# Scale half of the modulation weights first, the shift added later, and the last attention periods reordered

### Which function is being tuned?

```python
# per sample: h = layer_norm(x)*g + b for 2048 tokens of 1024, hc the same for 256 context tokens
shift, scale, gate = split(silu(c) @ w_ada + b_ada, 3)
p = (h * (1 + scale) + shift) @ w_in              # 1024 -> 2464
q_a, kv_a, k_r, z_a, x_m, o_m, z_m = split(p, SPLITS)
xc = silu(dwconv3(x_m)); q = headwise(xc, w_mq); k = headwise(xc, w_mk); v = headwise(x_m, w_mv)
g = concat([q, k, v]) @ w_gate + b_gate           # mLSTM gates
h_f, h_b = mlstm(q, k, v, g), mlstm reversed      # 4 heads of 128, state from the context tokens
att = softmax((qn kn' + qr kr') * 96**-0.5) v     # 8 heads, 2048 queries x 2304 keys
y = concat([att * silu(z_a), mix(h_f + h_b, o_m, xc) * silu(z_m)]) @ w_out
out = layer_norm(2**0.25 * h + gate * y) * ln_g + ln_b
```

### What does the change do?

The weights of the shift are no longer loaded with those of the scale, but in two transfers behind the loads of x. Blocks 0 to 2 (EARLY) are multiplied by the scale only and projected; the product of the shift with the projection weights (`bx`) is made later and added to xmT, and the shift itself is added to uT for the later stage. Pairs 5 to 8 get scale and shift in ScalarE's gathering, one activation per 128-row chunk. The lists of steps of all engines in the front are written anew. In the last period of attention the mix of the last chunk comes after part of the output projection, and the evictions of output halves come earlier from period 4 on.

```diff
-    groups = [("w", 0, i) for i in range(3)] + [("wgc", 0, 0), ("wqk", 0, 0), ("ada", 0, 0)]
-    for j in range(6):
-        if j < 5:
-            groups += [("x", j, f) for f in range(4)]
-        if j >= 1:
-            groups += [("c", j - 1, f) for f in range(4)]
-            groups += [("v", j - 1, f) for f in range(ntile(j - 1))]
-        if j == 1 or j >= 3:
-            i = 0 if j == 1 else j - 2
-            groups.append(("g", i, 0))
-            groups += [("k", i, f) for f in range(ntile(i))]
-    groups += [("g", 4, 0)] + [("k", 4, f) for f in range(4)] + [("gate", 0, 0)]
+    EARLY = (0, 1, 2)
+
+    def all_of(kind, j):
+        n = {"x": 4, "c": 4, "g": 1}.get(kind) or ntile(j)
+        return [(kind, j, f) for f in range(n)]
+
+    groups = [("w", 0, i) for i in range(3)] + [("wgc", 0, 0), ("wqk", 0, 0), ("scale", 0, 0)]
+    groups += all_of("x", 0) + all_of("x", 1) + all_of("x", 2) + [("shift", 0, 0), ("bx", 0, 0)]
+    for kind, j in (("c", 0), ("v", 0), ("c", 1), ("v", 1), ("g", 0), ("k", 0), ("x", 3), ("c", 2), ("v", 2), ("g", 1), ("k", 1),
+                    ("x", 4), ("c", 3), ("v", 3), ("g", 2), ("k", 2), ("c", 4), ("v", 4), ("g", 3), ("k", 3), ("g", 4), ("k", 4)):
+        groups += all_of(kind, j)
+    groups.append(("gate", 0, 0))
...
-            e.wait_ge(d_wxm[1], 16)
...
-                eng.dma_start(out=wadab[:, 2 * c:2 * c + 2, :], in_=wada_v[:, 2 * c:2 * c + 2, 0:2048]).then_inc(d_wada[c], 16)
+                eng.dma_start(out=wadab[:, 2 * c:2 * c + 2, 1024:2048], in_=wada_v[:, 2 * c:2 * c + 2, 1024:2048]).then_inc(d_wada[c], 16)
...
+            e.wait_ge(d_xt[3], 32)
+            for c in range(2):
+                eng.dma_start(out=wadab[:, 4 * c:4 * c + 4, 0:1024], in_=wada_v[:, 4 * c:4 * c + 4, 0:1024]).then_inc(d_wada[6], 16)
             normalise(5)
...
-                e.wait_ge(v_uT, 5)
+                e.wait_ge(v_fu, len(EARLY))
...
-                e.wait_ge(v_uT, j + 1)
+                if j in EARLY:
+                    e.wait_ge(v_uT, j + 1)
+                else:
+                    e.wait_ge(a_uT, halves(j)[-1] + 1)
...
+                e.wait_ge(v_fx, min(nxt, EARLY[-1]) + 1)
...
+            def ada_half(kind, col, ready):
+                bk = bank(kind, 0, 0)
+                e.wait_ge(a_scc, 1)
+                for c in range(4):
+                    e.wait_ge(d_wada[ready[c][0]], ready[c][1])
+                    for n in range(8):
+                        for k in range(2):
+                            m = eng.matmul(bk[:, c * 16 + 2 * n:c * 16 + 2 * n + 2], lhsT=wadab[:, 2 * c + k, col + n * 128:col + n * 128 + 128],
+                                           rhs=scc[:, 2 * c + k, :], start=(k == 0), stop=(k == 1))
+                m.then_inc(t_ring, 1)
+
+            ada_half("scale", 1024, ((0, 16), (1, 16), (2, 16), (3, 16)))
             project(0)
             project(1)
+            transposes(3)
+            transposes(4)
+            project(2)
+            ada_half("shift", 0, ((6, 32),) * 4)
+            bk = bank("bx", 0, 0)
+            e.wait_ge(v_AB, 5)
+            for f in range(4):
+                for k in range(8):
+                    m = eng.matmul(bk[:, 2 * f:2 * f + 2], lhsT=wxm[:, k, f * 128:(f + 1) * 128], rhs=Bb[:, k, :], start=(k == 0), stop=(k == 7))
+            m.then_inc(t_ring, 1)
             conv(0)
             tokens("v", 0)
-            transposes(3)
+            conv(1)
+            transposes(5)
+            tokens("v", 1)
             gates(0)
             tokens("k", 0)
-            transposes(4)
-            for j in range(2, 5):
-                project(j)
-                conv(j - 1)
-                tokens("v", j - 1)
-                if j >= 3:
-                    gates(j - 2)
-                    tokens("k", j - 2)
+            transposes(6)
+            project(3)
+            conv(2)
+            transposes(7)
+            tokens("v", 2)
+            gates(1)
+            tokens("k", 1)
+            transposes(8)
+            project(4)
+            conv(3)
+            tokens("v", 3)
+            gates(2)
+            tokens("k", 2)
             conv(4)
...
+                if i >= 5:
+                    e.wait_ge(v_AB, 4)
+                    for c in range(8):
+                        e.wait_ge(t_tr, 2 * i + 1 + c // 4)
+                        m = eng.activation(out=uT[:, c, i * 256:(i + 1) * 256], in_=ps_t[i % 2][c // 4][:, c % 4, :], func=AF.Identity,
+                                           scale=AB[:, 0, 0, c:c + 1], bias=AB[:, 0, 1, c:c + 1])
+                    m.then_inc(a_uT, 1)
+                    return
...
             x_features(0)
+            rstd(3, 4, 6)
             x_features(1)
-            rstd(3, 5, 6)
+            rstd(4, 5, 8)
+            gather(3)
+            gather(4)
+            x_features(2)
             c_features(0)
             v_tokens(0)
-            gather(3)
+            c_features(1)
+            gather(5)
+            v_tokens(1)
             k_tokens(0)
-            gather(4)
-            for j in range(2, 7):
-                if j < 5:
-                    x_features(j)
-                if j < 6:
-                    c_features(j - 1)
-                    v_tokens(j - 1)
-                if j >= 3:
-                    k_tokens(j - 2)
+            gather(6)
+            x_features(3)
+            c_features(2)
+            gather(7)
+            v_tokens(2)
+            k_tokens(1)
+            gather(8)
+            x_features(4)
+            c_features(3)
+            v_tokens(3)
+            k_tokens(2)
+            c_features(4)
+            v_tokens(4)
+            k_tokens(3)
+            k_tokens(4)
...
-                                          scalar1=AB[:, jj, 0, c:c + 1], scalar2=AB[:, jj, 1, c:c + 1],
-                                          op0=ALU.mult, op1=ALU.add)
+                                          scalar1=AB[:, jj, 0, c:c + 1], scalar2=None, op0=ALU.mult)
                 m.then_inc(v_uT, 1)
+
+            def shift_u(j):
+                jj = 1 if j == 0 else 0
+                t0, N = BLOCKS[j]
+                for c in range(8):
+                    m = eng.tensor_scalar(out=uT[:, c, t0:t0 + N], in0=uT[:, c, t0:t0 + N],
+                                          scalar1=AB[:, jj, 1, c:c + 1], scalar2=None, op0=ALU.add)
+                m.then_inc(v_fu, 1)
+
+            def shift_x(j):
+                jj = 1 if j == 0 else 0
+                t0, N, c0 = xcols(j)
+                for f in range(4):
+                    if f % 2 == 0:
+                        e.wait_ge(a_ring, free_at[gno["x", j, f]][1])
+                    m = eng.tensor_scalar(out=xmT[:, f, c0:c0 + N], in0=xmT[:, f, c0:c0 + N],
+                                          scalar1=bxs[:, f, jj:jj + 1], scalar2=None, op0=ALU.add)
+                m.then_inc(v_fx, 1)
...
             x_feature(0, 1)
+            statistics(3)
             x_feature(0, 3)
+            normalise(3)
             x_feature(1, 1)
-            statistics(3)
             statistics(4)
+            normalise(4)
             x_feature(1, 3)
-            normalise(3)
-            normalise(4)
+            modulate(2)
+            x_feature(2, 1)
+            x_feature(2, 3)
+            ada_sum("shift", 0, 3)
+            e.wait_ge(v_ring, v_at["shift", 0, 0])
+            eng.tensor_tensor(out=AB[:, :, 1, :], in0=AB[:, :, 1, :], in1=ada[:, 0:8, :].rearrange("p c b -> p b c"),
+                              op=ALU.add).then_inc(v_AB, 1)
+            e.wait_ge(v_AB, 4)
+            eng.tensor_copy(out=Bb[:].rearrange("p c b -> p b c"), in_=AB[:, :, 1, :]).then_inc(v_AB, 1)
+            bk = done("bx", 0, 0)
+            eng.tensor_copy(out=bxs[:], in_=bk[:, 0:8].rearrange("p (f b) -> p f b", b=2)).then_inc(v_ring, 1)
+            e.wait_ge(v_ring, v_at["bx", 0, 0])
+            for j in EARLY:
+                shift_x(j)
             v_tokens(0)
+            statistics(5)
+            v_tokens(1)
             gate_rows(0)
             k_tokens(0)
-            statistics(5)
-            modulate(2)
             statistics(6)
-            for j in range(2, 7):
-                for f in (1, 3):
-                    if j < 5:
-                        x_feature(j, f)
-                    if j < 3:
-                        statistics(7 + f // 2)
-                if j < 4:
-                    modulate(j + 1)
-                if j < 6:
-                    v_tokens(j - 1)
-                if j >= 3:
-                    gate_rows(j - 2)
-                    k_tokens(j - 2)
-                if j == 6:
-                    bk = done("gate", 0, 0)
-                    eng.tensor_tensor(out=ada[:, 16:24, :], in0=bk[:, 0:16].rearrange("p (n b) -> p n b", b=2),
-                                      in1=vecs[:, V_BADA + 16:V_BADA + 24].unsqueeze(2).to_broadcast([128, 8, 2]),
-                                      op=ALU.add).then_inc(v_ring, 1)
+            x_feature(3, 1)
+            statistics(7)
```

(83 more changed lines are left out.)

### What does the profiler show before the change?

How to read it: one execution, slowest core, us unless ns; L and a number is a source line. 1 busy time by engine, 2 the same in 40 slices (tenths; PEclk the granted TensorE clock), 3 DMA queues, 4 the chain that set the end, 5 groups by cost and what they waited for, 6 DMA issues and landing times. The chain is left out here.

```text
span 632.7 us, 16268 instructions; the slowest of 8 cores (625.7 to 632.7 us)
## 1 busy us (share of the span) xinstructions
PE 528.6 (84%) x5413; PEld 319.3 (50%) x5503; DVE 432.4 (68%) x1165; ACT 439.4 (69%) x641; POOL 301.4 (48%) x317
## 2 busy tenths in 40 slices
PE   0338599977887999999989898999999999999893
PEld 0235345553443555555556565555655555555441
DVE  2755864335786765777877866678777777777767
ACT  2121555543665555566589999999999999999752
POOL 5000366933443543221111557776667767667414
PEclk9968799978998999999999999999999999999898
DMA  8996588279000934000048323201242232211004
GB/s 173 209 157 201 161 162 131 103 55 67 16 2 1 148 24 68 3 1 1 3 94 183 77 71 103 67 35 44 93 135 70 68 102 68 68 40 64 27 9 166
DMA packets 40592, 51.68 MB, mean 82 GB/s; under 512 B 9952, under 2 KB 31456, under 8 KB 40384
## 3 DMA queue, kind: packets, MB, share of 16 engines
q1 hardware_dynamic: 24640, 36.51, 20.4%
q0 software_dynamic: 15872, 14.14, 17.5%
HBM read 50.90 MB, written 10.49 MB: 97 GB/s over the span
## 5 line engine op out<-in xcount | busy, mean ns | idle before, releaser
L1724 ACT ACTIVATE PT<-pair 128x1024 bf16<-128x1024 f32 x245 | 236.5, 1043 | 9.8 <-PE pair L1652 7.8
L1652 PE MATMUL pair<-Qh,Kn 128*128 128x512 bf16 x406 | 123.1, 379 | 5.2 <-ACT PT L1724 2.2
L1668 PEld LDWEIGHTS pair<-VA,PT 128*128 128x128 bf16 x1960 | 87.8, 98 | 45.7 <-issue 1.7
L1668 PE MATMUL pair<-VA,PT 128*128 128x65 bf16 x1960 | 95.9, 193 | 0.4 <-DVE tri_f L1794 0.4
L1676 PE MATMUL pair<-wout,ycatT 128*128 128x512 bf16 x235 | 66.8, 382 | 6.7 <-ACT PT L1724 1.9
L809 POOL TENSOR_TENSOR Vw<-Vtm,wt 128x516 bf16<-128x516 bf16 x36 | 38.5, 1074 | 69.7 <-PE pair L961 65.3
L1039 ACT ACTIVATE Cs<-Cst,Et 128x129 bf16<-128x129 f32 x128 | 40.8, 393 | 12.7 <-DVE Cst L1144 12.7
L1724 ACT ACTIVATE wkv<-pair 128x1024 bf16<-128x1024 f32 x43 | 45.3, 1054 | 1.3 <-PE pair L1652 0.7
L337 PE MATMUL pair<-uT,rope 128*128 128x512 bf16 (+1 forms) x156 | 36.1, 396 | 11.6 <-DVE uT L546 11.1
L1652 PE MATMUL pair<-Qh,Kh 128*128 128x512 bf16 x134 | 40.6, 378 | 3.6 <-ACT PT L1724 1.7
L1652 PEld LDWEIGHTS pair<-Qh,Kn 128*128 128x128 bf16 x432 | 32.4, 97 | 21.7 <-issue 6.2
(11 more groups left out here) (268 smaller groups left out, 1176.7 us busy)
## 6 DMA issues: line engine op xcount, KB each, us to landing
ycatT<-w_ada POOLq DMA_DIRECT2D x6, 1024.0 KB, 21.2
extra<-x SPq DMA_DIRECT2D x6, 512.0 KB, 9.6
Kh<-x SPq DMA_DIRECT2D x6, 512.0 KB, 9.6
out<-uT SPq DMA_DIRECT2D x12, 256.0 KB, 2.6
uT<-x SPq DMA_DIRECT2D x10, 256.0 KB, 3.4
out<-xcT SPq DMA_DIRECT2D x10, 256.0 KB, 2.5
qnT<-x SPq DMA_DIRECT2D x4, 512.0 KB, 6.2
WBb<-w_in POOLq DMA_DIRECT2D x2, 1024.0 KB, 18.7
```

What stands on the lines that cost most here:

```text
L1652: m = eng.matmul(SC[pair_no(g)][:, 512 * k:512 * k + 512], lhsT=KA[hp][a][:, kt * 128:kt * 128 + 128], rhs=Qh[a][:], start=True, stop=True)
L1668: m = eng.matmul(ACC[:, t, 0:65], lhsT=PT[slot_no(g)][:, k, 128 * t:128 * t + 128], rhs=VA[:, kt, 2 * hp + a, 0:65], start=(kt == 0 and t ...
L1724: eng.activation(out=PT[slot_no(g)].rearrange("p k t -> p (k t)"), in_=SC[pair_no(g)][:], func=AF.Exp, scale=ATT_SCALE).then_inc(a_exp, 1)
```

### How long did it take before?

| | |
|---|---|
| median of 3 runs | 638.45 us (634.63 to 640.08) |
| profiled execution, its own time | 634.24 us |
| span of its slowest core | 632.7 us (cores 625.7 to 632.7) |
| TensorE matmul busy | 528.6 us, 84% |
| ScalarE busy | 439.4 us, 69% |
| VectorE busy | 432.4 us, 68% |
| GpSimd busy | 301.4 us, 48% |
| granted TensorE clock, 40 to 60 us | 0.68 |
| granted TensorE clock, 80 to 120 us | 0.99 to 1.00 |

### What happened to the run time?

New time over old: 1.0853, so slower.

The changed kernel takes 691.88 us (median of 4 runs) against 639.27 us for the kernel before beside it; the ratio is 1.0853, 95% interval 1.0802 to 1.0903. The medians include a disturbed execution or two, which the ratio leaves out. On the 638.45 us of before that is 693 us: 8.5% slower, a little above the predicted range.

The account below looks back on a forecast made before the run. The prediction took the front to be bound by what TensorE waits for: 638.4 us plus 44 for a later front, minus 3 at the end, gives 679 us, range 658 to 692, with 0.88 on slower by over 1%.

Parts of the forecast that it names:

- Scale half first, 5 to 6 us won: Front: half the modulation weights loaded first, so the first projection starts near 42 us instead of 47.47, 5 to 6 won.
- Block 2 projected at about 72 us: Front: block 2 follows the earlier first projection and ends at about 72 us, where before it ended near 86.
- TensorE waits for the chain of statistics, normalisation, transposes and gathering: Front: TensorE waits 10 to 11 us before project(3) and project(4) each, some 5 before transposes(5), 2 before transposes(7).
- K block 2 done near 152 us: Front: after the chain waits, the transposes of K block 2 end near 152 us, where they ended at 120.5.
- The residual tiles, 23.4 us of GpSimd's work, behind the shift: Front's end: residual tiles, hidden before, wait for shift_u(2) until 156 us, end near 179, hold all engines until about 181.
- 50 us late; I take 44, since some chains will overlap: Next stage's start: 50 us late by the serial terms, 44 taken as likeliest because some chains will overlap.
- The late periods, 3 us won: Kernel's end: the mix moved behind three outputs removes a 1.9 us TensorE wait and ScalarE gaps, 3 us won.
- The way to the other side, statistics in VectorE's gaps: Front: statistics done early in VectorE's gaps, residual tiles cost nothing, front 6 us early, 629 us; over 1% faster 0.07.

### Why was the prediction right about the sign and too small?

The main cause of the outcome: the change serialised the front. From token pair 5 on, VectorE's list puts each pair's statistics behind evictions of what TensorE does just before it needs that pair. And GpSimd's residual tiles wait for the last addition of the shift to uT. Moving the statistics alone took the kernel from 8.5% to 5.3% over before (666.06 against 632.53 us). Taking the residual wait out as well brought it to 2.7% (649.18 us). These two edits add no work and take none away, and they return 21 + 17 us, about 70% of the loss. The other 30% was not taken apart.

- **Scale half first, 5 to 6 us won: half right.** The first projection started at 44.30 us instead of 47.47, 3.2 us. It was to start near 42, but the projection weights landed late, because loads of x no longer waited for them. With the loads of x held back until the weights had landed, as before, it started at 39.27 us, and the second stage still began only 2.5 us sooner. The Trainium skill, page "DMA: Bandwidth & Descriptors", section "Queues, rings and completion order", says that each DMA engine goes round the queues it has work for, packet by packet. The trace agrees in so far as the weights landed later with the loads of x beside them, 39.6 us after issue against 29.0 us without; the order of the packets no run shows.
- **Block 2 projected at about 72 us: right but for 2.5 us.** It ended at 74.5, before at 85.9.
- **TensorE waits for the chain of statistics, normalisation, transposes and gathering: right.** Predicted were 10 to 11 us before the projections of blocks 3 and 4, 5 us before the transposes of pair 5 and 2 us before those of pair 7. Measured were 7.61 + 3.64 and 7.47 + 3.63, 5.16 and 1.69 us. With the statistics moved early in VectorE's list, the 21.9 us of these that were waits for normalised tiles vanished.
- **K block 2 done near 152 us: too early by 10.** It ended at 161.75. The sum had no term for V tokens held behind ScalarE's gathering (1.93 + 3.15 us), had the gathering at 3 us (3.76 measured), and had no term for the clock. The granted clock over 100 to 120 us was 0.56, between 1.2 and 2.4 GHz and near the lower. The 31 recorded matmuls of the projection of block 3 took 9.60 us and those of block 4 9.34 us. Block 4 before, at a granted clock of 1.00:

```profile
107.82 6.85 PE L337 MATMUL pair<-uT,rope 128*128 128x512 bf16 x31 [0.38 <-DVE Ktm L627]
```

  The two projections together cost about 5 us more. The waits for the statistics alone did not bring this about: with the statistics early the same projections still took 9.63 and 9.54 us, behind waits of 3.6 and 4.0 us for the gathering.
- **The residual tiles, 23.4 us of GpSimd's work, behind the shift: right.** They ran from 164.59 to 187.92 us, 23.3 us, and kept TensorE idle for 17.0 us after its last work of the front. Removing the wait alone did not win this back: the second stage then began 6 to 7 us earlier, not the 16 expected, since GpSimd slowed VectorE's additions. Only with the statistics early as well was it worth 16.9 us.
- **"50 us late; I take 44, since some chains will overlap": this step failed.** The front came 57.9 us late, 13.9 us more than the 44. Six of these are the discount, for which the rows gave no support: the predicted waits of TensorE all came at full size. The other 8 are what the sum of 50 left out or had too small: V tokens behind the gathering (5.1 us), the clock (about 5 us) and the late weights (2.5 us), which add up to more than 8, as other terms were a little too large. The undiscounted sum, 638.4 + 50 - 3 = 685 us, would have been 1% low; the predicted 679 us was 2% low, and its upper bound of 692 us just short of 693.
- **The late periods, 3 us won: the right way, half the size.** Alone on the kernel before they gave 0.23%, 1.5 us, and in the changed kernel the time from the second stage to the end fell by 1.0 us. TensorE's wait of 1.9 us for the mix went, and at the same transposes a wait of 1.2 us for an output half came.
- **The way to the other side, statistics in VectorE's gaps, did not open.** VectorE had the gap, 6.1 us idle before 71 us, but a list is carried out in order.

What stays open: the last 16.5 us of the front. With the statistics early and the residual wait out, TensorE still waited 7.1 us for ScalarE's gathering ahead of two projections, 6.6 us for V tokens behind it, 9.9 us for the projection weights and 4.1 us for VectorE's scaling, 27.7 us in all, where before it waited 11.1 us ahead of the projections and 3.6 us for the modulation weights. The difference is 13 us, read from the waits. No run took the 16.5 us apart, so what the shift's extra work and the lower clock have in it is not known.

### What carries over to other kernels?

When lists of steps are written anew, follow one item through all engines, and ask at each hand-over what stands ahead of it in the next engine's list: a statistics step 3 us long, placed behind an eviction that it doesn't need, cost TensorE a wait of 7.5 us. A wait that only paces (here GpSimd behind VectorE) must move with the work it paces, or it becomes the stage's end. And a sum of serial terms read from rows should not be rounded down without a row that shows the overlap: here what was left out of it was more waiting.

### What did the runs show of the hardware that was not expected?

VectorE's bf16 additions in SBUF with a per-partition scalar took 4 times as long beside GpSimd's two-input float32 operations. In the changed kernel with the residual wait removed, 8 of 128x256 took 6.89 us instead of 1.65, and 8 of 128x512 8.66 us instead of 2.18. Not all of the additions slowed. GpSimd's operations and single additions of this run, in order of time, then a cast of VectorE from PSUM in the same stretch and GpSimd's last operation:

```profile
153.73 2.35 POOL L306 TENSOR_TENSOR extra<-extra,ycatT 128x1024 f32<-128x1024 f32 x1
153.78 2.39 DVE L599 TENSOR_SCALAR uT<-uT,AB 128x256 bf16<-128x256 bf16 x1
156.22 2.35 POOL L308 TENSOR_TENSOR extra<-extra,ycatT 128x1024 f32<-128x1024 f32 x1
156.28 2.37 DVE L599 TENSOR_SCALAR uT<-uT,AB 128x256 bf16<-128x256 bf16 x1
...
160.02 0.68 DVE L671 CAST xmT<-pair 128x512 bf16<-128x512 f32 x1
...
169.01 2.47 POOL L308 TENSOR_TENSOR qnT<-qnT,ycatT 128x1024 f32<-128x1024 f32 x1
```

An addition that starts just after a GpSimd operation lasts until that operation ends, 2.4 us instead of 0.28; the ones between two of GpSimd's operations run at their own speed. GpSimd's own operations grew only from 2.35 to 2.47 us, and VectorE's casts from PSUM kept their 0.68 us. The Trainium skill, page "SBUF — State Buffer", section "SBUF: two separate sides", says that VectorE, in its modes that use two ports, and GpSimd share a pair of ports as an exclusive lock: whoever comes first holds it for the whole instruction, and the other is blocked. The trace agrees: the slowed additions end within 0.15 us of the end of the GpSimd operation that was running. That a port is the cause is what the Trainium skill says; the runs here show only who waited for whom.

The granted TensorE clock was 0.56 over 100 to 120 us of the changed kernel, where TensorE was busy 10.0 of 20 us. It was 0.85 in the same stretch of the kernel with the statistics early and the residual wait out, where TensorE was busy 16.5 us. The two do not go together in every stretch: over 120 to 140 us of the changed kernel the clock was 0.78, with TensorE busy only 8.7 us.
